# Expert rows gathered by token-expert pair and summed with four 128x32 stationaries side by side, in a two-block transformer kernel

**Trace summary.** The page is one execution under the profiler, slowest core; times in us unless marked ns, Lnnn a source line. Parts: engine busy times, 40 slices in busy tenths (PEclk is TensorE's granted clock), DMA queues, the critical chain, the costliest instruction groups (busy, mean ns, idle before and its releaser), DMA issues.

```text
span 3780.1 us, 36816 instructions
## 1 busy us (share of the span) xinstructions
PE 3047.1 (81%) x11983; PEld 2052.7 (54%) x11983; DVE 2053.9 (54%) x4412; ACT 1022.8 (27%) x1783; POOL 1038.5 (27%) x1028
## 2 busy tenths in 40 slices
PE   5986777777764987677777766899889979998898
PEld 2444344434422455244444424689778967986697
DVE  5535666665644544666666643645454555555554
ACT  0111121212210110121212213344434434444343
POOL 0002666666660001666666670000000000000000
PEclk9998889988876998888888888789969986998699
DMA  7714999999996723999999994235413441444143
GB/s 289 271 67 155 355 377 384 361 365 333 355 339 228 267 100 109 359 378 371 366 373 354 340 350 155 89 116 196 153 70 134 179 143 45 164 172 156 45 178 122
DMA packets 306341, 884.68 MB, mean 234 GB/s; under 512 B 21160, under 2 KB 31232, under 8 KB 306048
## 3 DMA queue, kind: packets, MB, share of 16 engines
q0 software_dynamic: 147456, 536.94, 37.8%
q1 hardware_dynamic: 158720, 345.85, 25.3%
HBM read 881.66 MB, written 1.05 MB: 234 GB/s over the span
## 4 chain that ended last, share of the span: by engine, by line
PE 60%; issue 14%; POOL 9%; DVE 8%; DMA 5%; ACT 3%; POOLq 0%; SPq 0%; DVEq 0%; ACTq 0%
PE lin L724 12%; PE lin L538 8%; PE lin L766 6%; PE lin L767 6%; PE lin L768 6%; POOL proj L1712 5%; DMA proj<-in_expert_u,eidx 4%; PE psT L704 4%; POOL vbuf L1712 3%; PE psS L575 2%; PE lin L604 2%; PE psT L518 2%; PE psT L766 2%; PE psT L767 2%; PE psT L768 2%
## 5 line engine op out<-in xcount | busy, mean ns | idle before, releaser
L724 PE MATMUL lin<-vbuf,ring 128*128 128x512 f32 x2048 | 949.8, 627 | 378.8 <-ACT ring L989 368.2
L724 PEld LDWEIGHTS lin<-vbuf,ring 128*128 128x128 f32 x2048 | 409.4, 202 | 910.3 <-issue 866.3
L1503 DVE CUSTOM_DVE_ANT_0 proj<-proj,tokb 128x1024 f32<-128x1024 f32 x512 | 626.4, 1226 | 503.8 <-DMA proj<-in_expert_u,eidx 485.8
L1712 POOL DMA_INDIRECT proj<-in_expert_u,eidx x512 | 534.1, 1043 | 891.1 <-DVEq L1494 705.0
L1224 DVE TENSOR_TENSOR weights_split<-ring,weights_split 128x1024 fp32r<-128x1024 f32 (+1 forms) x376 | 451.9, 1208 | 514.5 <-ACT weights_split L1035 513.7
L1712 POOL DMA_INDIRECT vbuf<-in_expert_v,eidx x512 | 504.2, 985 | 341.5 <-PE lin L724 253.4
L1035 ACT ACTIVATE weights_split<-ring 128x1024 fp32r<-128x1024 f32 (+1 forms) x376 | 391.7, 1046 | 569.6 <-PE lin L768 356.5
L989 ACT ACTIVATE ring<-const,actw 128x128 f32<-128x128 f32 x512 | 195.0, 398 | 584.1 <-PE lin L724 567.9
L538 PE MATMUL lin<-ring,xT 128*128 128x512 f32 x768 | 343.0, 608 | 5.6 <-DVE xT L1176 3.4
L538 PEld LDWEIGHTS lin<-ring,xT 128*128 128x128 f32 x768 | 149.0, 195 | 192.8 <-issue 185.1
L704 PE MATMUL psT<-xT,ring 128*128 128x256 f32 x1024 | 225.5, 381 | 0.0
(11 more groups left out here) (222 smaller groups left out, 3870.3 us busy)
## 6 DMA issues: line engine op xcount, KB each, us to landing
ring<-in_mlp_w_up SPq DMA_DIRECT2D x32, 2048.0 KB, 8.1
ring<-in_mlp_w_down SPq DMA_DIRECT2D x32, 2048.0 KB, 7.7
ring<-in_ada_w SPq DMA_DIRECT2D x24, 2048.0 KB, 12.8
ring<-in_w_in SPq DMA_DIRECT2D x16, 2048.0 KB, 11.9
ring<-in_w_query SPq DMA_DIRECT2D x16, 2048.0 KB, 16.9
ring<-in_diff_w_in SPq DMA_DIRECT2D x12, 2048.0 KB, 7.9
ring<-in_moba_w_in SPq DMA_DIRECT2D x6, 2048.0 KB, 7.9
ring<-in_w_attn_o SPq DMA_DIRECT2D x4, 2048.0 KB, 11.4
```

What stands on the lines that cost most here:

```text
L724: mm = pe.matmul(lin[:, 2 * half + t, :], diag[:, n % DB, :], vbuf[:, n % GB, half * 512:(half + 1) * 512], start=False, stop=False, skip_ ...
L1503: dve.tensor_tensor_reduce(ubuf[:, n % GB, :], ubuf[:, n % GB, :], tokb[:, t, :], 1.0, 0.0, ALU.mult, ALU.add, hdot[:, cb, k:k + 1]).then_ ...
L1712: pool.indirect_dma_start(out=buf[:, n % GB, :], out_offset=None, in_=table[which], in_offset=bass.IndirectOffsetOnAxis(ap=eidx[:, cb, k:k ...
```

**Starting point.**

- time before, median of 3 runs: 3778.62 us (3775.35 to 3786.74)
- the profiled execution: its own time, and its span: 3782.0 us, 3780.1 us
- busy share of the span: PE / PEld / DVE / ACT / POOL: 81% / 54% / 54% / 27% / 27%
- PE and DMA in the page's 40 slices of 94.5 us, slices 4 to 12: PE 867777777, DMA 499999999 (tenths), 155 to 384 GB/s
- indirect DMAs (queue 0): bytes, in 1024 issues: 536.94 MB
- w_query loads, both layers: 16 of 2048 KB
- first and last start of the indirect DMAs, layer 1; layer 2: 343.1 and 1126.4 us; 1489.7 and 2270.5 us
- last matmul of the expert sums, layer 1; layer 2: 1138.8 us; 2282.8 us

**Task.**

```python
def peer_ffn(xm, w_query, sub_keys, expert_u, expert_v):      # per layer; 8 heads, 16 experts per token and head
    q = (xblk @ w_query).reshape(B, TOKEN_BLOCK, N_PEER_HEADS, 2, SUBKEY_DIM)
    s = jnp.einsum('bthpd,hpnd->bthpn', q, sub_keys).astype(jnp.float32)
    vals, idx = lax.top_k(s, PEER_TOPK)
    # sums and indices of the 16 x 16 pairs of candidates: cand, cand_idx
    top_s, pos = lax.top_k(cand, PEER_TOPK)
    eidx = jnp.take_along_axis(cand_idx, pos, axis=-1)
    g = jax.nn.softmax(top_s, axis=-1).astype(xblk.dtype)
    u = expert_u[eidx]
    h = jnp.einsum('btd,bthkd->bthk', xblk, u)
    act = jax.nn.gelu(h, approximate=False) * g
    return jnp.einsum('bthk,bthkd->btd', act, expert_v[eidx])
```

**Patch.** The u side keeps its layout: one gather for each of the 16 experts of a token. On the v side a gather now brings the rows of 8 tokens with all 16 experts of each (one pair of token and expert for each partition), so 16 gathers cover the 128 tokens of a chunk, and the sum over a token's experts is a sum over partitions. For that the indices and the weights are spread by VectorE under a mask and turned into columns by one matmul each with a 0/1 matrix (`indices_by_pair`, `weights_by_pair`). VectorE builds, for a chunk, 16 stationaries of 128x32 in one instruction from PSUM (`stationaries`); the 16 diagonal matrices of a chunk that ScalarE wrote are gone. A stationary writes 32 of the 128 output partitions, so four consecutive matmuls write the four different quarters. A set is 4 gathers and 8 matmuls; there are 4 sets, each with buffers of its own, so 16 v buffers instead of 8. GpSimd issues the 16 u rows of a chunk and then the 16 v rows of the chunk before it; it waits for u buffers and for v buffers once for each 4 rows. TensorE works out a query between the two chunk sums of a head, and its transposed sub keys go to another PSUM tile.

```diff
@@ -48,9 +48,10 @@
 NEXP = NKEY * NKEY
 TOPK = 16
 GB = 8
-DB = 4
-V0 = GB + 2 * NT * TOPK
+NSET = 4
+SETROWS = TOPK // NSET
 LANDED = 16 * PH * NT * TOPK // GB
+VLANDED = 16 * SETROWS * PH * NT
...
     put("iota", np.broadcast_to(np.arange(16, dtype=np.float32), (P, 16)))
+
+    row = np.arange(P)
+    put("m8", (row[:, None, None] % 8 == np.arange(8)[None, :, None]) & np.ones((1, 1, 16), bool))
+    put("g16", row[:, None] // 8 == np.arange(16)[None, :])
+    put("m32", np.arange(32)[None, None, :] == 8 * np.arange(4)[None, :, None] + row[:, None, None] // 16)
     return t
...
+        pr1 = pr[:, :, :, :].rearrange("p a b s -> p (a b s)")
+
+        def vrow(i):
+
+            if i < 8:
+                return vbuf[:, i, :]
+            if i < 12:
+                return ring3[:, (i - 8) * D:(i - 7) * D]
+            return ring2[:, (i - 12) * D:(i - 11) * D] if i < 15 else pr1
+
+        def idx_at(cb):
+            return psS[:, 0, 32 * (cb % 2):32 * (cb % 2) + TOPK]
+
+        def w_at(cb):
+            return psS[:, 0, 32 * (cb % 2) + 16:32 * (cb % 2) + 32]
         mixw = vbuf[:, 7, 512:1024].rearrange("p (g n) -> p g n", g=NPG)
         ones = vbuf[:, 7, 0:P]
         ada_acc = rope_t[:, :, :].rearrange("p (a b) n -> p a (b n)", a=2)
...
@@ -695,17 +733,18 @@
                         wait_loop(pe, sk_used, h)
                     for q in range(2):
                         for c in range(2):
-                            mm = pe.transpose(psS[:, 0, (2 * q + c) * NKEY:(2 * q + c + 1) * NKEY],
+                            mm = pe.transpose(psT[:, 0, (2 * q + c) * NKEY:(2 * q + c + 1) * NKEY],
                                               skn[:, j, q, c * P:(c + 1) * P], ident)
                     mm.then_inc(sk_done, 1)
                     wait_loop(pe, ld[j], (h - j) * 8 + 16 * (qbase + 1))
-                    for b in range(4):
+                    for b in (2, 3, 0, 1):
+                        if b == 0:
+                            wait_loop(pe, sk_used, h + 1)
                         for k in range(KC):
                             mm = pe.matmul(psT[:, b // 2, (b % 2) * S:(b % 2 + 1) * S], ring[:, j, k, b * P:(b + 1) * P],
                                            xT[:, k, :], start=(k == 0), stop=(k == KC - 1))
                     mm.then_inc(q_done, 1)
                     wait_loop(pe, q_used, h + 1)
-                    wait_loop(pe, sk_used, h + 1)
                     for t in range(NT):
                         for q in range(2):
                             for c in range(2):
@@ -714,16 +753,37 @@
                                                start=(c == 0), stop=(c == 1))
                     mm.then_inc(ps_done, 1)
 
-                def expert_sum(h, j, t):
-
-                    for k in range(TOPK):
-                        n = 16 * (NT * j + t) + k
-                        wait_loop(pe, dg_done, (h - j) * 32 + n + 1)
-                        wait_loop(pe, v_ld[n % GB], l * LANDED + (h - j) * 64 + 16 * (n // GB + 1))
+                def indices_by_pair(c, cb):
+
+                    wait_loop(pe, ri_ready, c + 1)
+                    if isinstance(c, int) and c == 1:
+                        pe.wait_ge(it_used, 1)
+                    pe.matmul(idx_at(cb), rep_i[:, cb % 2, :], cst("g16"), start=True, stop=True,
+                              skip_group_check=True).then_inc(it_done, 1)
+
+                def weights_by_pair(h, j, t, ahead=True):
+
+                    cb = NT * j + t
+                    c = (h - j) * 2 + cb
+                    wait_loop(pe, rw_ready, c + 1)
+                    if ahead or cb < 3:
+                        wait_loop(pe, it_used, c + 2)
+                    pe.matmul(w_at(cb), rep_w, cst("g16"), start=True, stop=True, skip_group_check=True).then_inc(wt_done, 1)
+
+                def expert_sum(h, j, t, ahead=True):
+
+                    cb = NT * j + t
+                    c = (h - j) * 2 + cb
+                    wait_loop(pe, wst_ready, c + 1)
+                    for s in range(NSET):
+                        if s == 2 and ahead:
+                            indices_by_pair(c + 2, cb + 2)
+                        wait_loop(pe, v_ld[s], l * VLANDED + (h - j) * 128 + 64 * (cb + 1))
                         for half in range(2):
-                            mm = pe.matmul(lin[:, 2 * half + t, :], diag[:, n % DB, :],
-                                           vbuf[:, n % GB, half * 512:(half + 1) * 512], start=False, stop=False,
-                                           skip_group_check=True)
+                            for b in range(4):
+                                mm = pe.matmul(lin[32 * b:32 * b + 32, 2 * half + t, :], wst[:, cb % 2, 4 * b + s, :],
+                                               vrow(SETROWS * s + b)[:, half * 512:(half + 1) * 512], start=False, stop=False,
+                                               skip_group_check=True)
                         mm.then_inc(v_free, 1)
 
                 query(0, 0, True)
...
-                    query(2 * hp + 1, 1, False)
-                    for t in range(NT):
-                        expert_sum(2 * hp, 0, t)
-                    query(2 * hp + 2, 0, False)
-                    for t in range(NT):
-                        expert_sum(2 * hp + 1, 1, t)
-                query(PH - 1, 1, False)
+                    for j in range(2):
+                        weights_by_pair(2 * hp + j, j, 0)
+                        expert_sum(2 * hp + j, j, 0)
+                        weights_by_pair(2 * hp + j, j, 1)
+                        query(2 * hp + 2 + j, j, False)
+                        expert_sum(2 * hp + j, j, 1)
                 for j in range(2):
                     for t in range(NT):
-                        expert_sum(PH - 2 + j, j, t)
+                        weights_by_pair(PH - 2 + j, j, t, ahead=(j == 0))
+                        expert_sum(PH - 2 + j, j, t, ahead=(j == 0))
                 for b in range(4):
                     mm = pe.matmul(lin[:, b, :], ident, cst("zero"), start=False, stop=True, skip_group_check=True)
                 mm.then_inc(lin_done, 2)
...
-                    wait_loop(act, w_ready, c + 1)
-                    for k in range(TOPK):
-                        n = 16 * cb + k
-                        wait_loop(act, v_free, (h - j) * 32 + (n + 1 - DB + V0))
-                        act.activation(diag[:, n % DB, :], ident, ACT.Copy, scale=actw[:, cb, k:k + 1]).then_inc(dg_done, 1)
 
                 query_copies(0)
...
@@ -1478,7 +1536,7 @@
                     link(dve.tensor_tensor(m(0), down(vals[:, 0, :]), along(vals[:, 1, :]), ALU.add))
                     if not (isinstance(h, int) and h < 2):
 
-                        wait_loop(dve, v_free, h * 32 + (16 * t + 16 + V0 - 64), alone=True)
+                        wait_loop(dve, v_free, h * 8 + (4 * t - 8), alone=True)
                     top16(sc2[:, 0, :], sc2[:, 1, :], 256, tops[:, cb, :], posu[:, 0, :])
                     link(dve.tensor_scalar(nmx[:, cb, :], tops[:, cb, 0:1], -1.0, None, ALU.mult))
                     link(dve.tensor_scalar(posu[:, 1, :], posu[:, 0, :], 4, None, ALU.logical_shift_right))
@@ -1490,10 +1548,24 @@
                         link(dve.tensor_reduce(posfl[:, 2 + q, :], m(4 + q), AX, ALU.add))
                     link(dve.scalar_tensor_tensor(out=posfl[:, 0, :], in0=posfl[:, 2, :], scalar=float(NKEY), in1=posfl[:, 3, :],
                                                   op0=ALU.mult, op1=ALU.add))
-                    link(dve.tensor_scalar(eidx[:, cb, :], posfl[:, 0, :], base_f[:, 0:1], None, ALU.add))
+                    link(dve.tensor_scalar(posfl[:, 1, :], posfl[:, 0, :], base_f[:, 0:1], None, ALU.add))
+                    link(dve.tensor_copy(eidx[:, cb, :], posfl[:, 1, :]))
                     dve.sem_inc(idx_ready, 1)
-
-                def dots(h, j, t):
+                    if not (isinstance(h, int) and h == 0):
+                        wait_loop(dve, it_done, h * 2 + (t - 1))
+                    dve.tensor_tensor(rep_i[:, cb % 2, :].rearrange("p (a k) -> p a k", k=TOPK),
+                                      along8(posfl[:, 1, :]), m8[:, :].rearrange("p (a k) -> p a k", k=TOPK),
+                                      ALU.mult).then_inc(ri_ready, 1)
+
+                def along8(a):
+                    return a.rearrange("p (a k) -> p a k", a=1).to_broadcast([P, 8, TOPK])
+
+                def take_indices(c, cb):
+
+                    wait_loop(dve, it_done, c + 1)
+                    dve.tensor_copy(eidxT[:, cb % 4, :], idx_at(cb)).then_inc(it_used, 1)
+
+                def dots(h, j, t, ahead=True):
 
                     cb = NT * j + t
                     c = (h - j) * 2 + cb
@@ -1509,24 +1581,45 @@
                     wait_loop(dve, gelu_ready, c + 1)
                     link(dve.scalar_tensor_tensor(out=actw[:, cb, :], in0=eg[:, cb, :], scalar=ers[:, cb, 1:2], in1=gel[:, cb, :],
```

(177 more changed lines are left out.)

**Effect.** The kernel now needs 3.4% more time.

The kernel became slower: 3910.72 us median (3900.09 to 3915.96, 8 runs) against 3780.49 us (3773.29 to 3786.74, 8 runs) for the kernel before on the same chips, a ratio of 1.0342 with a 95% interval of 1.0326 to 1.0357.

A forecast was written before the change was run, and what follows sets the result against it. Bounds: DMA (45 to 47 us a chunk) and GpSimd (43 us), plus a short stall, giving 46.3 us a chunk. Saving 2 us over 14 chunks and two layers, 56 us, gave 3724 us, range 3665 to 3800 us.

The forecast's parts named there:

- a short stall: Expert part, each chunk: dots follow stationaries and the whole preceding sum, hidden by only 8 u buffers; within 46.3 us a chunk.
- The strongest way to lose: Chunk sums: four 128x32 matmuls run one after another; about 57 us a chunk, 4025 us; slower in all 0.20.
- The floors: Expert part, per chunk: DMA bytes at 378 to 400 GB/s take 45 to 47 us; GpSimd's own floor 43 us.
- v rows no longer wait for their own chunk's weights: Expert part: 16 v buffers filled a chunk later, leaving the floors and a short stall, 46.3 us a chunk.
- a layer's start and end cancel: Each layer: the head gains some 10 us, fetching only u rows; the tail loses as much, with 32 v rows left.
- TensorE's halved busy time is worth nothing: Expert part: TensorE's busy time, like ScalarE's diagonals, was off the limit and counts for nothing.

**Why the prediction was wrong.**

The forecast was 3724 us, faster with a chance of 0.72; measured were 3910.72 us, 3.4% slower and outside the range of 3665 to 3800 us.

**The main cause.** VectorE runs its program in order, and the change put two waits for TensorE into it ahead of the next chunk's dot products with the u rows (the dots; a chunk is one head's work on 128 tokens): the copy of that chunk's indices, which TensorE makes halfway through the sum of the chunk two before it, and the stationaries, which need that sum's end. VectorE idled 356.1 us before the copy alone. The dots free the u buffers, of which there are only 8, and GpSimd waited for them in fours. GpSimd stood 287.4 us for dots, against 16.4 us before the change. So the DMA, which sets the pace of this part, ran dry: 125 GB/s over 5 us where it had just moved 404, and 2 GB/s over 5 us in the next chunk. A chunk took 52.1 us instead of 48.3 us. With both waits moved behind work that doesn't need them the kernel took 3774.11 us, the time before the change; with GpSimd also waiting for each u buffer by itself it took 3658.46 us, 3.3% faster than before the change, at 43.3 us a chunk. Gathers, column quarters, matmul order and the 16 v buffers were the same in all of these.

**The step that failed** is the term called "a short stall": the prediction saw that the dots follow the stationaries, which follow the whole preceding sum, with 8 u buffers to hide it, and put all of it into 46.3 us a chunk, 1.3 us above the 45 us of the DMA at its best. A chunk took 52.1 us. The prediction mis-sized the term in two ways. It didn't see the copy of the indices, which stands before the search: 356.1 us of waiting in 28 pieces, and the 12 us search comes after each instead of inside it. And it didn't count that the ninth u row waits for the fourth dot: GpSimd's wait for dots came to 287.4 us, 9 us for each of the 32 chunks. Each was small when taken away alone (37 us with the copy moved, 15 us with the stationaries moved, 37 us with a wait for each u row) and 252 us together. For the two moves, 137 us together, the trace shows why: with the copy out of the way the wait before the stationaries rose from 70.2 to 325.3 us.

**The strongest way to lose was named by the wrong cause.** It had the four 128x32 matmuls of a group run one after another, 57 us a chunk. They overlapped: 16 records took 1.92 us at the full clock, against 7.5 us at the pace of the old sums. The loop that it named (sum, stationaries, dots, gathers) was slow all the same, since the sum spends its time on the landing of the v rows and not on TensorE's work: its four sets started 5.1 us apart (747.37, 752.50, 757.62 and 762.74 us), and each took 1.92 to 3.64 us.

**What was right.** The floors, nearly: the prediction put the DMA's at 45 to 47 us a chunk and GpSimd's at 43 us. The kernel with all three edits takes 43.3 us, at GpSimd's floor and some 2 us under the DMA's. The DMA moved 400 GB/s there over 500 us, so 378 GB/s, read from a good stretch before the change, was too low a rate for its limit; stretches of 10 to 20 us before the change already reached 400 to 410 GB/s. That v rows no longer wait for their own chunk's weights was right too: GpSimd's wait for v buffers fell from 253.4 us to 0.6 us. So was, in sum, that a layer's start and end cancel: beside the 15 chunk times they took 7 us more in layer 1 and 1 us more in layer 2. That TensorE's halved busy time is worth nothing was neither shown nor refuted, since no run had the new gathers with the old sums.

**What stays open.** Whether the DMA or GpSimd's issues hold the best kernel at 43.3 us a chunk was not taken apart; both are nearly full. Before the dots of 4 chunks VectorE stood 20.2 us in all for a reason that the profile doesn't show. The split between the two waits of VectorE isn't to be had, since they cover each other. How much more u buffers would give was not tried, nor the sum by column quarters within the old order of gathers. About 31 of the 116 us that the wait before each row gave beside the two moves are not in GpSimd's wait for dots; part may be the issues, whose mean fell from 1109 to 1092 ns for u rows and from 1105 to 999 ns for the v rows of the first eight buffers.

**What to carry to other kernels.**

When a change moves work off one engine and puts a new dependency into another's program, follow that program in order: each wait stands before everything written behind it, and the one that counts is the one ahead of the work that frees the buffers of the limiting resource. Place the consumer of a late result behind work that doesn't need it, and release scarce buffers one at a time. If taking away one wait gives little, look for a second one that covers it before dropping the theory: here three edits gave 37, 15 and 37 us alone and 252 us together.

**What the runs showed of the hardware.**

- The DMA moved 4 KB rows gathered by GpSimd at 400 GB/s over 500 us, and up to 414 GB/s in 5 us. The Trainium skill (DMA: Bandwidth & Descriptors, Specifications) lists about 358 GB/s as the limit of the memory for one core and 435 GB/s as that of the fabric. The first is the half of 716 GB/s that falls to each of two cores; here one core ran the program, and the measurement lies above it.
- A gather's issue took 0.94 us on GpSimd beside the top-16 search of VectorE, and up to 1.99 us beside the dot products, which read two operands from SBUF. The Trainium skill (SBUF — State Buffer, SBUF: two separate sides) describes such a lock between a VectorE operation with two SBUF inputs and a GpSimd operation that reads SBUF; the trace fits that, but no run took it apart.
- With TensorE busy for 192 us of 500 instead of 391 the mean granted clock fell from 0.89 to 0.68, and a set of overlapping matmuls took 3.64 us at 0.50 (1.2 GHz) instead of 1.92 us at 1.00 (2.4 GHz). No cost of it shows: the sums wait for the landing of their rows, and the kernel with all three edits was 3.3% faster than before the change at 0.71.
